# Filter blocks and retention tables of a hybrid backbone step: decay tiles a step ahead, differences on GpSimd, one normaliser turn, tables beside the last block

## What was changed

- `f1`: the decay tile of position tile tt+1 is issued before the absolute values of tile tt; the difference is made on GpSimd.
- The normaliser row is no longer patched into the sum's first row: `br` has 128 partitions, zero but for the first, and is one more matmul of each `f2` step, with the cosine matrix's first tile. The per-block turn through TensorE to columns is dropped; each block's row is stored to HBM, and all eight are read back, turned and inverted once, after head 0's projection.
- Half of the modulation of the first two column groups goes to GpSimd.
- The retention tables and the loads for them move beside the last filter block, in the room of the input tiles.
- The retention gain is no longer multiplied into the gate tile on VectorE: it is the scale of the copy to `yretT`. The gate tile is float32.

```diff
-    shared = np.concatenate([flat(a) for a in (np.eye(128), badaT, gnorm, hsw, fcw, retpc, lgb)], axis=1)
+    shared = np.concatenate([flat(a) for a in (np.eye(128), badaT, gnorm, hsw, fcw, retpc, lgb, _fm(g("ret_gn")[0], 8))], axis=1)
...
     hts = [p2([128, 512], F32, f"hts{i}x") for i in range(2)]
     w3s = [p2([65, 512], F32, f"w3s{i}x") for i in range(2)]
+    cfP = p2([128, 2, 128], BF16, "cfP")
+    sfP = p2([128, 2, 128], BF16, "sfP")
     p5 = Bump(mem, (R5, END))
     adec = [p5([128, 768], F32, f"adec{i}x") for i in range(2)]
     habs = [p5([128, 512], BF16, f"habs{i}x") for i in range(2)]
     ne = p5([1, 512], F32, "ne")
-    br = p5([1, 512], F32, "br")
+    br = p5([128, 512], BF16, "br")
     mrow0 = p5([2, 512], F32, "mrow0")
-    hrow = [p5([1, 256], F32, f"hrow{i}x") for i in range(2)]
...
         for kc in kcs:
-            S.op("dve", lambda e: e.tensor_scalar(dst[:, kc, c0:c0 + n_], dst[:, kc, c0:c0 + n_], vec[:, which, v, kc:kc + 1],
+            S.op("pool" if which == 0 and g < 2 and kc % 2 else "dve", lambda e: e.tensor_scalar(dst[:, kc, c0:c0 + n_], dst[:, kc, c0:c0 + n_], vec[:, which, v, kc:kc + 1],
                                                   modT[:, sh0 + kc, v:v + 1], ALU.mult, ALU.add),
                  r=[dst.b[g]] + vec.b + mb, w=[dst.b[g]])
...
                      r=[CB] + ha.b, w=PB(5), sig=(hf == 1))
 
+        def env(tt):
+            E_ = Et[tt % 2]
+            S.op("act", lambda e: e.activation(E_[:], adec[i_][:, 0:512], AF.Exp, scale=negt[:, tt:tt + 1]), r=adec[i_].b + [CB], w=E_.b)
+
         hmm(0)
+        env(0)
         for tt in range(NT):
             bank = 6 + tt % 2
             E_, H_, A_ = Et[tt % 2], hts[tt % 2], habs[tt % 2]
-            S.op("act", lambda e: e.activation(E_[:], adec[i_][:, 0:512], AF.Exp, scale=negt[:, tt:tt + 1]), r=adec[i_].b + [CB], w=E_.b)
             if tt + 1 < NT:
                 hmm(tt + 1)
+                env(tt + 1)
             S.op("dve", lambda e: e.tensor_tensor(H_[:], pbank[bank][:, :], E_[:], ALU.mult), r=PB(bank) + E_.b, w=H_.b)
             if tt in (0, 8):
                 S.op("dve", lambda e: e.memset(H_[0:1, 256:512], 0.0), w=H_.b)
-                S.op("dve", lambda e: e.tensor_copy(hrow[tt // 8][:], H_[0:1, 0:256]), r=H_.b, w=hrow[tt // 8].b)
             S.op("act", lambda e: e.activation(A_[:], H_[:], AF.Abs), r=H_.b, w=A_.b)
             S.op("dve", lambda e: e.tensor_tensor(s_bf[i_][:, tt, :], H_[:, 0:256], H_[:, 256:512], ALU.add), r=H_.b, w=[s_bf[i_].b[tt]])
-            S.op("dve", lambda e: e.tensor_tensor(d_bf[i_][:, tt, :], H_[:, 0:256], H_[:, 256:512], ALU.subtract), r=H_.b, w=[d_bf[i_].b[tt]])
+            S.op("pool", lambda e: e.tensor_tensor(d_bf[i_][:, tt, :], H_[:, 0:256], H_[:, 256:512], ALU.subtract), r=H_.b, w=[d_bf[i_].b[tt]])
             if tt >= 1:
                 nrm(tt - 1)
             yield
@@ -845,17 +850,10 @@
 
         i_ = cb % 2
         S.op("dve", lambda e: e.tensor_scalar(ne[:], pbank[5][0:1, :], FILTER_EPS, None, ALU.add), r=PB(5), w=ne.b)
-        S.op("dve", lambda e: e.tensor_tensor(br[:].rearrange("p (g c) -> p g c", c=256), ne[:].rearrange("p (g c) -> p g c", c=256),
+        S.op("dve", lambda e: e.tensor_tensor(br[0:1, :].rearrange("p (g c) -> p g c", c=256), ne[:].rearrange("p (g c) -> p g c", c=256),
                                               adec[i_][0:1, 512:768].unsqueeze(1).to_broadcast([1, 2, 256]), ALU.mult),
              r=ne.b + adec[i_].b, w=br.b)
-        for g in range(2):
-            S.op("dve", lambda e: e.tensor_tensor(s_bf[i_][0:1, g * 8, :], br[:, g * 256:(g + 1) * 256], hrow[g][:], ALU.add),
-                 r=br.b + hrow[g].b, w=[s_bf[i_].b[g * 8]])
-        for q in range(4):
-            S.op("pe", lambda e: e.matmul(pbank[2][:, q:q + 1], ne[0:1, q * 128:(q + 1) * 128], ones_f[0:1, 0:1], start=True, stop=True),
-                 r=ne.b + [CB], w=PB(2), sig=(q == 3))
-        S.op("dve", lambda e: e.reciprocal(rn[:, cb, :], pbank[2][:, 0:4]), r=PB(2), w=rn.b)
-        S.op("dve", lambda e: e.tensor_scalar(rnn[:, cb, :], rn[:, cb, :], -1.0, None, ALU.mult), r=rn.b, w=rnn.b)
+        S.dma("sp", nscr[cb:cb + 1, :], ne[:], r=ne.b, w=[NSCR[cb]])
...
         for gt in range(5):
             ne_, cm, sm, t0, f0 = (4, cfG, sfG, 0, gt * 128) if gt < 4 else (1, cfP, sfP, 8, 0)
             for par in range(2):
+                if par == 0:
+                    gb = 0 if gt < 4 else 1
+                    S.op("pe", lambda e: e.matmul(pbank[3][:, 0:256], cm[:, 0, f0:f0 + 128], br[:, gb * 256:(gb + 1) * 256], start=True, stop=False),
+                         r=cm.b + br.b, w=PB(3), sig=False)
                 for (m_, x_, hf) in ((cm, s_bf[i_], 0), (sm, d_bf[i_], 1)):
                     for k in range(ne_):
                         tt = par * ne_ + k
                         S.op("pe", lambda e: e.matmul(pbank[3 + par][:, hf * 256:(hf + 1) * 256], m_[:, tt, f0:f0 + 128], x_[:, t0 + tt, :],
-                                                      start=(k == 0), stop=(k == ne_ - 1)),
+                                                      start=(k == 0 and par + hf > 0), stop=(k == ne_ - 1)),
                              r=m_.b + [x_.b[t0 + tt]], w=PB(3 + par), sig=(k == ne_ - 1))
             S.op("act", lambda e: e.activation(Cs[:], pbank[4][:, :], AF.Copy), r=PB(4), w=Cs.b)
...
+    def tables():
+        for h in range(8):
+            lf, lb = lg[:, h:h + 1], lg[:, 8 + h:9 + h]
+            e1, e2 = et_[:, 0, :], et_[:, 1, :]
+            S.op("act", lambda e: e.activation(e1, rct[:, 0, :], AF.Exp, scale=lf), r=rct.b + [LGB], w=[et_.b[0]])
+            S.op("act", lambda e: e.activation(e2, rct[:, 1, :], AF.Exp, scale=lb), r=rct.b + [LGB], w=[et_.b[1]])
+            S.op("dve", lambda e: e.scalar_tensor_tensor(e1, e1, KSCL, rct[:, 2, :], ALU.mult, ALU.mult), r=rct.b + [et_.b[0]], w=[et_.b[0]])
+            S.op("dve", lambda e: e.scalar_tensor_tensor(e2, e2, KSCL, rct[:, 3, :], ALU.mult, ALU.mult), r=rct.b + [et_.b[1]], w=[et_.b[1]])
+            S.op("dve", lambda e: e.tensor_tensor(msum[:, h, :], e1, e2, ALU.add), r=[et_.b[0], et_.b[1]], w=[msum.b[h]])
+            S.op("act", lambda e: e.activation(xi_bc[:, 2 * h, :], rct[:, 4, :], AF.Exp, scale=lf), r=rct.b + [LGB], w=[xi_bc.b[h]])
+            S.op("act", lambda e: e.activation(xi_bc[:, 2 * h + 1, :], rct[:, 5, :], AF.Exp, scale=lb), r=rct.b + [LGB], w=[xi_bc.b[h]])
+            yield
...
     for cb in range(8):
+        if cb == 7:
+            mem.free(*xin, *xn)
+            q2 = Bump(mem, (R2, R2 + 20480))
+            msum = q2([128, 8, 128], F32, "msum", nb=8)
+            xi_bc = q2([128, 16, 128], F32, "xi", nb=8)
+            ropeC = q2([128, 8, 64], F32, "ropeC")
+            ropeS = q2([128, 8, 128], F32, "ropeS")
+            rct = mem.at(R2 + 20480, [128, 6, 128], F32, "rct")
+            et_ = mem.at(R2 + 23552, [128, 2, 128], F32, "et", nb=2)
+            S.dma("sp", rct[:], din["retc"], w=rct.b)
+            S.dma("sp", ropeC[:], din["ropeC"], w=ropeC.b)
+            S.dma("sp", ropeS[:], din["ropeS"], w=ropeS.b)
         m_, t_, g_ = plan_[cb]
         jobs = [(f2(cb), 6), (side(m_, t_, g_), 3 * len(m_) + 3 * len(t_) + 4 * len(g_))]
         if cb < 7:
             jobs.append((f1(cb + 1), 11))
+        else:
+            jobs.append((tables(), 8))
         weave(*jobs)
-
-
+    nrows = q2([32, 128], F32, "nrows")
+    S.dma("sp", nrows[:], nscr.rearrange("c (q p) -> (c q) p", p=128), r=NSCR, w=nrows.b)
...
     w_open("R")
 
-    q2 = Bump(mem, (R2, R2 + 20480))
-    msum = q2([128, 8, 128], F32, "msum", nb=8)
-    xi_bc = q2([128, 16, 128], F32, "xi", nb=8)
-    ropeC = q2([128, 8, 64], F32, "ropeC")
-    ropeS = q2([128, 8, 128], F32, "ropeS")
     yretT = mem.at(R2 + 20480, [128, 8, T], BF16, "yret", nb=8)
-    S.dma("sp", ropeC[:], din["ropeC"], w=ropeC.b)
-    S.dma("sp", ropeS[:], din["ropeS"], w=ropeS.b)
...
-
-
-    tb = WS[1]
-    rct = tb["QKt"]
-    rc32 = rct.t[:].rearrange("p a b -> p (a b)").bitcast(F32)
-    S.dma("sp", rc32[:, 0:768], din["retc"].rearrange("p a b -> p (a b)"), w=rct.b)
-    et_ = tb["QKT"].t[:].rearrange("p a b c -> p (a b c)").bitcast(F32)
...
-            gs_ = Gs[ti % 2]
             S.op("act", lambda e: e.activation(Vh[:, ti, :], ps[:, 256:384], AF.Copy), r=PB(bank), w=[Vh.b[ti]])
             S.op("act", lambda e: e.activation(ZV[:, ti, 0:128], ps[:, 256:384], AF.Copy, scale=zcol[:, h:h + 1]), r=PB(bank) + zcol.b, w=[ZV.b[ti]])
             S.op("act", lambda e: e.activation(ZV[:, ti, 128:256], ps[:, 256:384], AF.Copy, scale=zcol[:, 8 + h:9 + h]), r=PB(bank) + zcol.b, w=[ZV.b[ti]])
-            S.op("act", lambda e: e.activation(gs_[:], ps[:, 384:512], AF.Silu), r=PB(bank), w=gs_.b)
-            S.op("dve", lambda e: e.tensor_tensor(Gn[:, ti, :], gs_[:], gn_bc[:, h * 128:(h + 1) * 128], ALU.mult), r=gs_.b + gn_bc.b, w=[Gn.b[ti]])
```

(56 more changed lines are left out.)

## The program it belongs to

```python
def hyena_filter_fft(L, w1, b1, w2, b2, w3, b3, freq, decay):
    ...
    h = (h @ w3 + b3).reshape(L, 2, HY_ORDER, D_HY)
    h = h * jnp.exp(-t[:, None, None, None] * jnp.abs(decay)[None])
    h_fwd, h_bwd = h[:, 0], h[:, 1]
    k = jnp.concatenate([h_fwd, zeros, h_bwd[1:][::-1]], axis=0)
    k = k / (jnp.sum(jnp.abs(k), axis=0, keepdims=True) + FILTER_EPS)
    return jnp.fft.rfft(k, axis=0)

# retention, per head; gamma = sigmoid(ret_decay_logit)
intra = where(diff >= 0, exp(log_g * diff), 0); xi = exp(log_g * (idx + 1))
o = groupnorm(o_f + o_b) * ret_gn
y_ret = o * silu(g)
```

## The kernel as it stood

| engine | busy us | share of the span | instructions |
|---|---|---|---|
| TensorE matmul (PE) | 2839.1 | 87% | 14926 |
| VectorE (DVE) | 1483.1 | 45% | 3227 |
| ScalarE (ACT) | 1006.8 | 31% | 2005 |
| GpSimd (POOL) | 116.2 | 4% | 223 |

### Profiler output for the unedited kernel

One profiled execution on the slowest core, in us unless ns is written; L12 is line 12 of the kernel. 1 busy time (PEld: TensorE's weight loads), 2 busy tenths in 40 slices (PEclk: granted clock), 3 DMA queues, 4 the chain that ended last, 5 costly groups with the idle time before them and its releaser, 6 DMA issues.

```text
span 3266.4 us, 42404 instructions; the slowest of 8 cores (3239.4 to 3266.4 us)
## 1 busy us (share of the span) xinstructions
PE 2839.1 (87%) x14926; PEld 1476.1 (45%) x14926; DVE 1483.1 (45%) x3227; ACT 1006.8 (31%) x2005; POOL 116.2 (4%) x223
## 2 busy tenths in 40 slices
PE   6777757787877887869999989799999999999988
PEld 2443323343444444434555544455555555544433
DVE  5555644454556666662222135555555555500112
ACT  3434334444442222211111123344444444400001
POOL 0000000000000000000000000000000000000000
PEclk8777778899988988889999999899999999999999
DMA  9545023553554344324333473233333333387978
GB/s 192 117 121 121 20 70 62 90 95 67 97 101 104 70 89 88 62 47 78 59 59 60 80 171 129 78 65 62 56 65 65 56 61 65 58 158 126 182 148 205
DMA packets 58718, 301.99 MB, mean 92 GB/s; under 512 B 5987, under 2 KB 17763, under 8 KB 27916
## 3 DMA queue, kind: packets, MB, share of 16 engines
q0 software_dynamic: 31536, 208.88, 36.8%
q1 hardware_dynamic: 26972, 90.40, 8.3%
HBM read 471.38 MB, written 36.73 MB: 156 GB/s over the span
## 4 chain that ended last, share of the span: by engine, by line
PE 71%; DVE 12%; ACT 7%; issue 5%; DMA 4%; DVEq 0%; ACTq 0%; SPq 0%; POOLq 0%
PE pb L1597 23%; PE pb L1677 10%; PE pb L1478 9%; PE pb L1295 6%; PE pb L1486 4%; PE pb L1035 3%; PE pb L753 3%; PE pb L871 3%; PE pb L811 2%; PE pb L1524 2%; PE pb L1384 2%; DMA xg0x<-xmd 2%; PE pb L1416 1%; PE pb L1414 1%; PE pb L760 1%
## 5 line engine op out<-in xcount | busy, mean ns | idle before, releaser
L1597 PE MATMUL pb<-h,ring 128*128 128x512 bf16 (+1 forms) x4224 | 766.2, 345 | 14.9 <-DVE h L799 9.3
L1597 PEld LDWEIGHTS pb<-h,ring 128*128 128x128 bf16 x4224 | 414.8, 98 | 365.4 <-issue 17.5
L1035 PE MATMUL pb<-ring,hT 128*128 128x512 bf16 x1280 | 312.2, 402 | 35.7 <-ACT Gs0x L1057 15.1
L1478 PE MATMUL pb<-hT,ring 128*128 128x512 bf16 (+1 forms) x1536 | 287.1, 345 | 0.0
L1295 PE MATMUL pb<-hT,ring 128*128 128x512 bf16 (+1 forms) x1152 | 236.0, 361 | 0.0
L1677 PE MATMUL pb<-ring,actB 128*128 128x512 bf16 x1000 | 224.5, 381 | 4.1 <-DMA ring<-wdn 4.0
L1035 PEld LDWEIGHTS pb<-ring,hT 128*128 128x128 bf16 x1280 | 127.2, 102 | 192.8 <-issue 70.8
L1478 PEld LDWEIGHTS pb<-hT,ring 128*128 128x128 bf16 x1536 | 150.8, 98 | 128.7 <-issue 3.4
L1524 PE MATMUL pb<-ring,merged 128*128 128x512 bf16 x640 | 145.6, 387 | 19.5 <-DVE h L792 11.2
L1295 PEld LDWEIGHTS pb<-hT,ring 128*128 128x128 bf16 x1152 | 115.9, 102 | 98.6 <-issue 22.1
L1606 ACT ACTIVATE uraw<-pb 128x512 f32<-128x512 f32 (+1 forms) x264 | 137.5, 521 | 70.1 <-DVE ob L1256 35.0
(11 more groups left out here) (369 smaller groups left out, 3651.2 us busy)
## 6 DMA issues: line engine op xcount, KB each, us to landing
ring<-wada POOLq DMA_DIRECT2D x48, 1024.0 KB, 14.2
ring<-wup POOLq DMA_DIRECT2D x44, 1024.0 KB, 8.1
ring<-wdn POOLq DMA_DIRECT2D x40, 1024.0 KB, 9.4
ring<-wqkvg POOLq DMA_DIRECT2D x16, 1024.0 KB, 11.5
ring<-wmg POOLq DMA_DIRECT2D x16, 1024.0 KB, 8.9
kscr<-Kst SPq DMA_DIRECT2D x8, 1280.0 KB, 4.4
ring<-whyA POOLq DMA_DIRECT2D x8, 1024.0 KB, 8.2
ring<-wmb POOLq DMA_DIRECT2D x16, 512.0 KB, 9.7
```

The source lines that it names most:

```text
L1035: S.op("pe", lambda e: e.matmul(pbank[bank][:, :], hT[:, kc, ti * 128:(ti + 1) * 128], wv[:, kc % 8, :], start=(kc == 0), stop=(kc == 15)) ...
L1478: S.op("pe", lambda e: e.matmul(pbank[b0 + i_][:, 0:n_], wg[:, kc, i_ * 128:(i_ + 1) * 128], hT[:, kc, c0:c0 + n_], start=(kc == 0), stop= ...
L1597: S.op("pe", lambda e: e.matmul(ps, wv[:, kc, p * 128:(p + 1) * 128], h2[:, kc, c0:c0 + n_], start=(kc == 0), stop=(kc == 15)), r=wb + [h2 ...
```

## Expected

The prediction took the turn between engines, none of them full, to bound a filter block. Gains of 30 us (filter blocks), 24 less 2 (tables) and 5 (gain product) led to its forecast of 3222 us, range 3185 to 3260.

## On the chip

The kernel now needs 2.8% less time.

The changed kernel took 3175.93 us (median of 4 runs, 3174.45 to 3182.4) against 3269.4 us for the kernel before on the same chips: ratio 0.9715, 95% interval 0.968 to 0.9749.

A forecast was written before the change was run, and what follows sets the result against it.

The forecast's parts named there:

- the third term: Retention: dropping the gain product from VectorE gives about 5 us.
- the filter blocks: Filter blocks: shortening the turn between engines saves 4 us a block, some 30 us.
- the tables: Retention tables and loads moved beside the last filter block: 24 us gained in head 0, less 2 for a longer block.
- head 0: Retention's first head: near TensorE's rate, 48 us with some waits, in place of about 70 up to the next weight wait.
- The decay tile: Filter blocks: a tile's product waits for its decay tile, 13.4 us before one product buffer; the change removes this.
- The subtractions: Filter blocks: 33 us of subtractions leave VectorE, of which a third is counted as gain.
- the normaliser's dropped turn: Filter blocks: each block's normaliser turn on TensorE leaves the path; its small matmuls are 14.7 us, 1.84 a block.
- 40 new matmuls: Filter blocks: 40 added 256-column matmuls cost 8 to 14 us, at an estimated 0.2 to 0.35 us each.
- The way to the other side: Slow GpSimd differences and modulation stall VectorE, one microsecond on each of 80 tiles: about 3298 us; chance of slower 0.04.

## Looking back

### Why the prediction was wrong

The measured time is 3176 us. The direction and the sizes of two of the three terms were right; the forecast of 3222 us, 53 us less than the 3275 us that it started from, missed because the third term, 5 us for the dropped gain product, was worth eight to nine times that. As written, the terms (30 us for the filter blocks, 24 less 2 for the tables, 5) add to 57 us and give 3218 us, not 3222, and the 70 less 48 us of its head 0 are 22, not 24; these slips are too small to matter here. With 42 to 47 us in place of the 5 the same terms add to 94 to 99 us; 93 were measured.

**The step that failed: the dropped gain product of retention, sized at 5 us, is 42 to 47 us.** In the kernel before with only this part changed the time falls by 1.29% (42 us), and in the changed kernel with only this part undone it rises by 1.45% (47 us). (The 95% intervals leave 6 us on either side of the first and 13 us of the second.) It is the main cause of the difference between forecast and measurement, and the largest single part of the gain of 93 us. The prediction gives no working for its 5 us; the product's busy time, 0.29 us on each of 80 tiles, would be 23 us, and it has no term for a wait. But the product had to wait for a Silu, and a Silu comes last of four ScalarE operations on a projection bank. At the first tile of the fourth head's projection in the kernel before (core 0; start, us, engine, operation; in brackets the idle time before it and what ended it):

```profile
650.62 0.42 DVE L1050 TENSOR_TENSOR QKt<-t10x,t20x 128x256 bf16<-128x256 f32 x1
...
651.24 0.37 ACT L1056 ACTIVATE ZV<-pb,zcol 128x128 bf16<-128x128 f32 x1
651.50 0.27 ACT L1057 ACTIVATE Gs0x<-pb 128x128 f32<-128x128 f32 x1
...
651.88 0.29 DVE L1058 TENSOR_TENSOR Gn<-Gs0x,gnbc 128x128 bf16<-128x128 f32 x1 [0.83 <-ACT Gs0x L1057]
...
652.09 1.28 DVE L1083 TENSOR_TENSOR Qx<-QKT,xi 128x512 bf16<-128x512 bf16 x2
```

VectorE is idle for 0.83 us, does 0.29 us of work, and only then comes to what the other head needs. With the change, at the same tile of the same head (core 5):

```profile
597.55 0.42 DVE L1050 TENSOR_TENSOR QKt<-t10x,t20x 128x256 bf16<-128x256 f32 x1
...
597.89 1.29 DVE L1081 TENSOR_TENSOR Qx<-QKT,xi 128x512 bf16<-128x512 bf16 x2
...
598.43 0.27 ACT L1056 ACTIVATE Gn<-pb 128x128 f32<-128x128 f32 x1
```

VectorE goes straight on to the product for the other head (`Qx`) while ScalarE is still at the bank. Over heads 1 to 7 the wait adds up to 96.7 us of VectorE in the kernel before, and is absent after (core 0 before; us in total, times, longest):

```profile
DVE Gn L1058 <- ACT Gs1x L1057: 57.4, 35, 2.9
...
DVE Gn L1058 <- ACT Gs0x L1057: 39.3, 35, 2.2
```

It reached TensorE as waits for what VectorE made late. The waits of TensorE in heads 1 to 7, before (core 0) and after (core 5; one of 0.3 us left out):

```profile
PE pb L1191 <- ACT yret L1194: 26.1, 7, 3.9
PE pb L1191 <- ACT yr L1187: 19.1, 7, 2.9
PE pb L1147 <- DVE SmA L1149: 19.0, 13, 2.0
PE pb L1035 <- DMA ring<-wqkvg: 9.1, 1, 9.1
PE pb L1035 <- ACT Gs1x L1057: 8.8, 7, 1.5
```

```profile
PE pb L1189 <- ACT yret L1192: 22.0, 7, 3.1
PE pb L1035 <- DMA ring<-wqkvg: 17.7, 7, 8.1
PE pb L1189 <- ACT yr L1185: 6.8, 7, 1.0
```

The sums are 82.1 and 46.5 us; their difference, 35.6 us, is about the 35.7 us that those heads became shorter on these cores. The waits for the scores' product and the Silu bank are gone, the one for the normalised rows is a third, and 8.6 us came back as a wait for weights.

That it is the wait and not the work is shown by a VectorE product of the same size, added per tile to the changed kernel on tiles that need nothing from ScalarE: retention grows by 5 to 7 us, against 34 to 48 us with the real product back.

A part of this term lies behind retention. From the end of retention to the end of the kernel the work is the same, yet the eight cores take 2323.9 us in the mean before and 2311.8 us after; with the real product put back they take 2324.3 us, and with only the gain moved in the kernel before 2315.0 us. So some 9 to 13 us of the 42 to 47 us are gained there. Why is not shown.

The trace of the kernel before had it: for 16 tiles of head 0 and the start of head 1, the two groups of the gain product show 2.3 us of work each behind 14.3 and 13.7 us of idle VectorE (in head 0 some of it behind table loads in front of the Silu). The prediction prices none of this idle time.

**The filter blocks, sized at 30 us: right in the sum, in part by luck.** Their last matmul starts at 408.0 to 418.2 us instead of 438.0 to 442.2 (means 414.4 and 440.8), 26 us. The make-up was not as told. The decay tile in its own step again makes the blocks 14 us longer by itself, close to its wait, as told. The subtractions, of which the prediction counted a third (11 us), gave nothing that could be measured: with them back on VectorE the blocks end 1.7 us later in the mean and the kernel takes 3179 us. The remaining 10 to 12 us fall by subtraction, if the parts add, to the normaliser's dropped turn and the smaller parts, for which the prediction's sum leaves about 6; that share was not run alone. The turn's 14.7 us of small matmuls are gone, and 40 new matmuls of about 0.35 us, 14.1 us in all, came in. So a part that gave nothing and a part that gave more than told made up for each other.

**The tables beside the last block, sized at 24 us less 2: right.** Head 0 runs 53.4 us from its first projection to the next weight wait, from 418.4 to 471.8 us, instead of 74.8 us. With tables and loads put back alone the kernel takes 0.81% (26 us, give or take 13) longer and retention 18 to 20 us. Some 3 us of head 0's gain belong to the gain product: from its first projection to that of head 1 the cores take 74.0 us in the mean before and 71.1 us with only the gain moved.

**The way to the other side, GpSimd holding VectorE up by a microsecond on each of 80 tiles: didn't come.** A difference takes 0.95 us there, but VectorE waited 1.3 us in all for a product buffer (core 5). The one place that shows GpSimd in VectorE's way is the shared modulation. The groups of that line from 300 to 430 us, after (core 5):

```profile
L800 POOL TENSOR_SCALAR hT<-hT,vec,modT 128x512 bf16<-128x512 bf16 x16 | 12.3, 768 | 22.9 <-DVE hT L800 22.9
L800 DVE TENSOR_SCALAR hT<-hT,vec,modT 128x512 bf16<-128x512 bf16 x16 | 8.2, 512 | 8.4 <-POOL hT L800 8.4
```

VectorE waits 8.4 us for GpSimd's alternate columns, since both write one tracked piece of `hT`, and one operation takes 512 ns with the differences on GpSimd and 408 ns with them on VectorE, 1.7 us over 16. The Trainium skill, page "SBUF — State Buffer", section "Who interferes with whom", says that VectorE in its two-port modes and GpSimd take a shared port pair by turns, and the second to issue waits for the whole instruction; the 512 against 408 ns agree with that in direction, though no run shows in which mode this operation runs. What the shared modulation costs or gives in all was not run alone. The page "GPSIMD Engine Reference" of the Trainium skill, section "Elementwise — side-by-side cycle accounting", has a float32 addition of 2048 elements about twice as slow on GpSimd as on VectorE; the trace has 0.95 against 0.42 us for a subtraction of 256 elements, 2.3 times.

### What to carry to other kernels

An operation on an in-order engine costs its wait for its producer as well as its busy time: read the idle time before its group, which is a sum over all its instructions, and ask who queues behind it. Work that can ride on an operation already there on the producing engine (here a per-channel scale on a copy, once the data is transposed) takes both away. Taking work off an engine whose time is not on the path gives nothing: here 33 us of subtractions moved off VectorE gave nothing that could be measured.

### What the runs showed of the hardware that had not been expected

Without the gain product on VectorE the cores part into two groups within retention. Before, and with the product put back, retention takes 488 to 492 and 467 to 470 us on all eight cores. After, it takes 419.5 to 421 us on cores 0, 3, 4 and 7, and 432 to 436 us on cores 1, 2, 5 and 6, and TensorE waits for the projection weights in it for 8 to 11 us in the first group and 17 to 19 us in the second. With the gain moved alone in the kernel before, the slower four were cores 1, 3, 4 and 7, so the split isn't fixed to a core; each time it is two cores of each die. Two groups are there before as well, but small within retention: cores 0, 3, 4 and 7 wait 9 us for weights in it and the others 7 us, and from its end to the end of the kernel they take 2331 to 2332 us against 2313 to 2318. The slowest core of the changed kernel is one of the group that waits more, at 3173 us, while the quicker four end at 3131 to 3141 us. What decides which cores get their weights later was not tried.
